# Output projection in three token passes, sample attention last, and later ada units

## The edit

Six things. (1) The output projection goes through three token parts: tokens 0-511 forward through the 16 output chunks, then tokens 512-767 and the sample tokens backward, then tokens 768-1023 forward. Two slots that held weight units of their own go; four units are loaded a second time. (2) x comes through ten chunk buffers in place of six, of which three served the first half. (3) Residual, second norm and modulation follow per part: part 0's residual is issued under pass 2, its modulation and part 1's residual under pass 3. (4) The FFN's first slice is ordered part 0, part 1 with the sample, part 2. (5) The sample's four attention slots come last, and their norm under the first pass of the projection. (6) In the input projection no ada unit follows weight units 1 to 3; twelve follow units 4 to 12, two of them after each of units 9 to 11.

```diff
...
-    WX = [sb("WX%d" % i, 11792 + 2048 * i, [UNITW], BF16) for i in range(4)]
+    WX = [sb("WX%d" % i, 11792 + 2048 * i, [UNITW], BF16) for i in range(2)]
+    xc = [sb("xc%d" % i, 16144 + 512 * i, [512]) for i in range(10)]
+    xC = sb("xC", 21264, [16, TS])
...
-    xc = [sb("xc%d" % i, o, [512]) for i, o in enumerate((19984, 20496, 21008, 16144, 16656, 17168))]
...
+    ADA_AFTER = {4: (16,), 5: (17,), 6: (18,), 7: (19,), 8: (20,), 9: (21, 22), 10: (23, 24), 11: (25, 26), 12: (27,)}
+    RINGU = [("a", n_) for n_ in range(16)]
+    for w_ in range(1, 13):
+        RINGU += [("i", w_)] + [("a", n_) for n_ in ADA_AFTER.get(w_, ())]
+    RINGU += [("a", n_) for n_ in range(28, 42)] + [("o", u_) for u_ in range(4)]
 
     def pos_ada(n):
-        return n if n < 16 else 17 + 2 * (n - 16) if n < 28 else 40 + n - 28
+        return RINGU.index(("a", n))
 
     def pos_in(w):
-        return 14 + 2 * w
-
-    def pos_wo(i):
-        return 54 + i
+        return RINGU.index(("i", w))
+
+
+
+    WGRP = [(0, 512), (512, 256), (768, 256), (TP, TS)]
+    WOJ = [(m_, 0) for m_ in range(16)] + [(m_, g_) for m_ in range(15, -1, -1) for g_ in (1, 3)] + [(m_, 2) for m_ in range(16)]
+    PART = [(0, 512), (512, 256), (768, 256)]
+
+    def wo_done(p, u):
+
+        return (2 * (u + 1), 16 + 4 * (8 - u), 48 + 2 * (u + 1))[p]
+
+
+    WOL = [(0, None), (1, None), (2, None), (3, None), (4, None), (5, None), (6, (0, 0)), (7, (0, 1)), (1, (1, 7)), (0, (1, 6)),
+           (6, (2, 0)), (7, (2, 1))]
...
-    SLOTS = [("s", i_, 0) for i_ in range(4)] + [("p", qb_, m_) for qb_ in range(8) for m_ in range(4)]
-    NS = len(SLOTS)
+    SLOTS = [("p", qb_, m_) for qb_ in range(8) for m_ in range(4)] + [("s", i_, 0) for i_ in range(4)]
...
+    X1S = [{k_: [i_ for i_ in range(16) if i_ * 5 // 8 + off_ == k_] for k_ in range(16)} for off_ in (1,)]
+    RS2 = {0: range(0, 4), 1: range(4, 8), 4: range(8, 12), 5: range(12, 16)}
+    MD1 = {2: range(0, 8), 3: range(8, 16)}
...
+    F1J = [(j_, (0, 512)) for j_ in range(8)] + [(j_, g_) for j_ in range(8) for g_ in ((512, 256), (TP, TS))] + [(j_, (768, 256)) for j_ in range(8)]
+    F1J += [(j_, g_) for j_ in range(8, 64) for g_ in GROUPS]
+    F1B = [0] + [32 + 24 * i_ for i_ in range(8)]
...
+        for i in range(10):
+            e.dma_start(out=xc[i], in_=xT[i * 128:(i + 1) * 128, 0:512]).then_inc(ld_xc[i], 16)
         e.dma_start(out=xC, in_=xT[:, TP:TM].rearrange("(k p) t -> p k t", p=128)).then_inc(ld_xC, 16)
-        for i in range(32):
-            kc, sl = i % 16, XCS[i]
-            o = 512 * (i // 16)
-            if XCP[i] is not None:
-                e.wait_ge(rs_x, XCP[i] + 1)
-            if sl >= 3:
-                e.wait_ge(wo_mm, 48)
-            e.dma_start(out=xc[sl], in_=xT[kc * 128:(kc + 1) * 128, o:o + 512]).then_inc(ld_xc[sl], 16)
+        for i in range(10, 48):
+            kc, (o, n) = i % 16, PART[i // 16]
+            e.wait_ge(rs_x, i - 9)
+            e.dma_start(out=xc[i % 10][:, 0:n], in_=xT[kc * 128:(kc + 1) * 128, o:o + n]).then_inc(ld_xc[i % 10], 16)
...
+        for i in range(6, 12):
+            u, (p, w) = WOL[i]
+            e.wait_ge(wo_mm, wo_done(p, w))
+            e.dma_start(out=ring[WOS[i]], in_=wout_d[u], max_dma_last_dim=4096).then_inc(ld_ring[WOS[i]], 16)
...
+        e.wait_ge(at_pv, NS)
+        e.tensor_tensor(OSG.rearrange("p c (b t) -> p c b t", t=4), ps[5].rearrange("p (b c t) -> p c b t", b=16, c=8),
+                        gA.unsqueeze(2).unsqueeze(3).broadcast_to([128, 8, 16, 4]), ALU.mult).then_inc(sm_g, 1)
+        e.wait_ge(sm_ra, 1)
+        e.tensor_tensor(MTA[:, 8, :, 0:TS], OSG, RAs.unsqueeze(1).broadcast_to([128, 8, TS]), ALU.mult).then_inc(sm_mt, 1)
...
+        e.wait_ge(cst2, 2)
+        e.wait_ge(rb3_a, 1)
+        modulate2(0)
+        modulate2(1)
+        e.wait_ge(rb2_a, 2)
+        for i in range(16):
+            residual(16 + i)
+            if i < 14:
+                modulate2(2 + i)
...
+        for k in range(16):
+            out_evict(16 + 2 * k)
+            out_evict(17 + 2 * k)
+            for i in X1S[0].get(k, ()):
+                x1_square(i)
         e.wait_ge(wo_ss, 48)
         e.wait_ge(rs_d, 16)
+        scale(RB2, 1, rb2_l, rb2_a)
+        e.wait_ge(x1_ss, 16)
+        scale(RB3, 0, rb3_l, rb3_a)
+        for k in range(16):
+            out_evict(48 + k)
+            if k == 0:
+                modulate2(0)
+                modulate2(1)
+            else:
+                if k < 15:
+                    modulate2(k + 1)
+                x1_square(15 + k)
...
+        for k in range(16):
+            for it in (16 + 2 * k, 17 + 2 * k):
+                if it == 17:
+                    e.wait_ge(sm_mt, 1)
+                out_group(it)
+                wo_sumsq(it - 2)
+            for i in X1S[0].get(k - 3, ()):
+                x1_sumsq(i)
+        for k in range(16):
+            out_group(48 + k)
+            wo_sumsq(46 + k)
+            if k >= 4:
+                x1_sumsq(12 + k)
...
+        e.wait_ge(md_a, 16)
+        for G in range(8):
             ffn1(G)
             if G == 0:
-                wo_sumsq(46)
-                wo_sumsq(47)
-            if G % 2 == 1 and 1 <= G // 2 < 7:
-                for kc in RSB[G // 2 - 1]:
-                    x1_sumsq(16 + kc)
+                wo_sumsq(62)
+                wo_sumsq(63)
+                for i in range(28, 30):
+                    x1_sumsq(i)
+            if G == 1:
+                for i in range(30, 32):
+                    x1_sumsq(i)
+                e.wait_ge(x1_sqc, 1)
+                for kc in range(16):
+                    x = e.matmul(ps[6][:, 256:320], ones_b, sqC[:, kc, :], start=False, stop=kc == 15)
+                x.then_inc(x1_ssc, 1)
+            for i in RS2.get(G - 2, ()):
+                x1_sumsq(32 + i)
         e.wait_ge(md_a, 32)
-        for G in range(16, 24):
+        e.wait_ge(md_d, 2)
+        for G in range(8, 24):
+            ffn1(G)
...
+        e.wait_ge(md_a, 48)
+        for G in range(24, 32):
             ffn1(G)
         for g in range(8):
             if g < 6:
                 ffn_ada(g)
             if g < 7:
-                for G in range(24 * g + 24, 24 * g + 48):
+                for G in range(F1B[g + 1], F1B[g + 2]):
...
```

More of the change, by code:

```diff
@@ L187, in build_program @@
     ada_order = [u for i in range(8) for u in (i, 8 + i)] + list(range(16, 48))
+    ADA_AFTER = {4: (16,), 5: (17,), 6: (18,), 7: (19,), 8: (20,), 9: (21, 22), 10: (23, 24), 11: (25, 26), 12: (27,)}
[3 more added lines that the diff above has]
+    RINGU += [("a", n_) for n_ in range(28, 42)] + [("o", u_) for u_ in range(4)]
     def pos_ada(n):
-        return n if n < 16 else 17 + 2 * (n - 16) if n < 28 else 40 + n - 28
+        return RINGU.index(("a", n))
     def pos_in(w):
-        return 14 + 2 * w
-    def pos_wo(i):
-        return 54 + i
+        return RINGU.index(("i", w))
[6 more added lines that the diff above has]
+           (6, (2, 0)), (7, (2, 1))]
+    WOS, WON, WO_AT = [], [], {}
+    wo_slot = {}
+    for i_, (u_, w_) in enumerate(WOL):
+        sl_ = (pos_ada(41) + 1 + u_) % 4 if i_ < 4 else i_ if i_ < 6 else wo_slot[w_[1]]
+        wo_slot[u_] = sl_
+        WOS.append(sl_)
+        WON.append((pos_ada(41) + 1 + u_) // 4 + 1 if i_ < 4 else 1 if i_ < 6 else 1 + max(WON[k_] for k_ in range(i_) if WOS[k_] == sl_))
+    for p_, us_ in enumerate((range(8), range(7, -1, -1), range(8))):
+        for u_ in us_:
+            upto = {0: 8, 1: 10, 2: 12}[p_]
+            WO_AT[(p_, u_)] = max(k_ for k_ in range(upto) if WOL[k_][0] == u_)
     ld_c = sem("ld_c")
@@ L230, in build_program @@
     wo_mm, wo_o, wo_sq, wo_ss = sem("wo_mm"), sem("wo_o"), sem("wo_sq"), sem("wo_ss")
-    ld_wx, ld_xc, ld_xC = [sem("ld_wx%d" % i) for i in range(4)], [sem("ld_xc%d" % i) for i in range(6)], sem("ld_xC")
+    ld_wx, ld_xc, ld_xC = [sem("ld_wx%d" % i) for i in range(2)], [sem("ld_xc%d" % i) for i in range(10)], sem("ld_xC")
     rb2_l, rb2_a, rb3_l, rb3_a = sem("rb2_l"), sem("rb2_a"), sem("rb3_l"), sem("rb3_a")
@@ L262, in mx_before @@
     def mx_before(t):
[L264 to L282, removed]
+        return 4 * min(t, NP) + 2 * max(0, t - NP)
+    X1S = [{k_: [i_ for i_ in range(16) if i_ * 5 // 8 + off_ == k_] for k_ in range(16)} for off_ in (1,)]
+    RS2 = {0: range(0, 4), 1: range(4, 8), 4: range(8, 12), 5: range(12, 16)}
+    MD1 = {2: range(0, 8), 3: range(8, 16)}
     TAIL = [(0, 512), (512, 384), (896, 192)]
     LAG = 4
-    FSEQ = [(1, G) for G in range(24)]
+    F1J = [(j_, (0, 512)) for j_ in range(8)] + [(j_, g_) for j_ in range(8) for g_ in ((512, 256), (TP, TS))] + [(j_, (768, 256)) for j_ in range(8)]
+    F1J += [(j_, g_) for j_ in range(8, 64) for g_ in GROUPS]
+    F1B = [0] + [32 + 24 * i_ for i_ in range(8)]
+    FSEQ = [(1, G) for G in range(32)]
     for g_ in range(8):
@@ L292, in build_program @@
         if g_ < 7:
-            FSEQ += [(1, G) for G in range(24 * (g_ + 1), 24 * (g_ + 2))]
```

(223 more changed lines are left out.)

205 lines of the change are left out of this document (81 added, 124 removed).

## The computation

```python
sh_m, sc_m, gt_m, sh_f, sc_f, gt_f = adaln_params(c, w_ada, b_ada)      # silu(c) @ w_ada + b_ada
h = rmsnorm(x, g_pre_mix) * (1 + sc_m) + sh_m
q, k, v, gu, gv = jnp.split(h @ w_in, SPLITS, axis=-1)
attn_out = attend(q, k, v)                                              # window 128, sinks, T5 bias
gmlp_out, v_rows = gmlp_spatial_gate(jax.nn.gelu(gu), jax.nn.gelu(gv), gmlp_w_s, gmlp_b_s, gmlp_v_gain)
merged = jnp.concatenate([rmsnorm(attn_out, g_attn_out), rmsnorm(gmlp_out, g_gmlp_out)], axis=-1)
x = x + gt_m * rmsnorm(merged @ w_out, g_post_mix)
h = rmsnorm(x, g_pre_ff) * (1 + sc_f) + sh_f
f = jnp.square(jax.nn.relu(h @ w_ff1)) @ w_ff2
x = x + gt_f * rmsnorm(f, g_post_ff)
```

## The kernel as it stood

| what | value |
|---|---|
| time, median of 3 runs | 1729.37 us (1726.84 to 1940.75) |
| profiled execution | 1733.68 us, span of the slowest core 1732.0 us |
| spans of the 8 cores | 1717.2 to 1732.0 us |
| mean granted TensorE clock | 0.920 to 0.924 |
| TensorE busy | 1487.4 us, 86% of the span |
| VectorE busy | 600.3 us, 35% |
| ScalarE busy | 430.7 us, 25% |
| GpSimd busy | 152.3 us, 9% |

### Its profile

The page is one execution under the profiler, slowest core; times in us unless marked ns, Lnnn a source line. Parts: engine busy times, 40 slices in busy tenths (PEclk is TensorE's granted clock), DMA queues, the critical chain, the costliest instruction groups (busy, mean ns, idle before and its releaser), DMA issues.

```text
span 1732.0 us, 30295 instructions; the slowest of 8 cores (1717.2 to 1732.0 us)
## 1 busy us (share of the span) xinstructions
PE 1487.4 (86%) x11348; PEld 814.5 (47%) x11348; DVE 600.3 (35%) x1462; ACT 430.7 (25%) x903; POOL 152.3 (9%) x196
## 2 busy tenths in 40 slices
PE   2346889988667988769999999999999999999982
PEld 1134777545454533324444444444444444444442
DVE  0051035346983034641101331332422423323353
ACT  2342123344663335341231001001011010010132
POOL 1010123010000000000000000000000000000034
PEclk9987989995556999989999999999999999999996
DMA  9999987876755457548445445454454454444049
GB/s 208 220 164 160 177 143 114 141 115 111 119 99 95 83 137 167 158 70 143 73 74 98 74 72 94 73 88 71 69 97 74 74 98 74 74 73 74 1 68 139
DMA packets 98766, 184.38 MB, mean 106 GB/s; under 512 B 10128, under 2 KB 17152, under 8 KB 98624
## 3 DMA queue, kind: packets, MB, share of 16 engines
q0 software_dynamic: 77488, 149.43, 53.4%
q1 hardware_dynamic: 14464, 24.09, 5.4%
q10 hardware_dynamic: 6672, 8.92, 1.4%
HBM read 304.54 MB, written 18.31 MB: 186 GB/s over the span
## 4 chain that ended last, share of the span: by engine, by line
PE 72%; DMA 11%; DVE 7%; issue 4%; ACT 2%; SPq 1%; DVEq 0%; another core or an unknown queue 0%; POOL 0%; POOLq 0%; ACTq 0%
PE ps L1428 27%; PE ps L1416 26%; PE ps L1219 6%; PE ps L1366 5%; DMA ring<-wada_u 5%; PE ps L1226 4%; DVE S L666 2%; DMA XT<-xT 2%; DMA xc<-xT 2%; DMA ring<-win_u 2%; DVE OT L748 1%; PE ps L1131 1%; DVE OT L745 1%; PE ps L1441 0%; SPq L354 0%
## 5 line engine op out<-in xcount | busy, mean ns | idle before, releaser
L1428 PE MATMUL ps<-HID,fring 128*128 128x512 bf16 (+3 forms) x3072 | 482.2, 318 | 0.0
L1428 PEld LDWEIGHTS ps<-HID,fring 128*128 128x128 bf16 x3072 | 238.6, 98 | 236.7 <-issue 1.6
L1416 PE MATMUL ps<-MTA,fring 128*128 128x512 bf16 (+1 forms) x1536 | 270.4, 320 | 18.0 <-ACT GU L1030 18.0
L1416 PE MATMUL ps<-GU,fring 128*128 128x512 bf16 (+1 forms) x1536 | 268.1, 318 | 0.0
L818 DVE TENSOR_TENSOR ACC<-ps,ACC 128x512 f32<-128x512 f32 (+2 forms) x336 | 170.9, 533 | 241.1 <-PE ps L1428 241.1
L1071 ACT ACTIVATE rl<-ps 128x512 f32<-128x512 f32 (+1 forms) x192 | 83.7, 470 | 665.9 <-PE ps L1416 665.0
L793 DVE TENSOR_TENSOR HID<-rl 128x512 bf16<-128x512 f32 (+1 forms) x192 | 97.3, 535 | 370.6 <-ACT rl L1071 370.6
L1416 PEld LDWEIGHTS ps<-MTA,fring 128*128 128x128 bf16 x1536 | 119.9, 98 | 141.8 <-issue 21.6
L1416 PEld LDWEIGHTS ps<-GU,fring 128*128 128x128 bf16 x1536 | 119.9, 98 | 122.0 <-issue 2.1
L1219 PE MATMUL ps<-ring,HT 128*128 128x256 bf16 (+1 forms) x1008 | 116.4, 279 | 12.3 <-DMA ring<-win_u 10.1
L453 POOL DMA_DIRECT2D fring<-wff_u x64 | 47.4, 741 | 820.2 <-PE ps L1428 364.2
(11 more groups left out here) (197 smaller groups left out, 1168.2 us busy)
## 6 DMA issues: line engine op xcount, KB each, us to landing
fring<-wff_u POOLq DMA_DIRECT2D x64, 1024.0 KB, 8.5
ring<-wada_u POOLq DMA_DIRECT2D x42, 1024.0 KB, 16.3
ring<-win_u POOLq DMA_DIRECT2D x12, 1024.0 KB, 12.2
XT<-xT SPq DMA_DIRECT2D x16, 608.0 KB, 35.6
xc<-xT SPq DMA_DIRECT2D x32, 256.0 KB, 6.1
yT<-OT ACTq DMA_DIRECT2D x32, 256.0 KB, 5.2
fring<-wada_u POOLq DMA_DIRECT2D x6, 1024.0 KB, 8.3
ring<-wout_u POOLq DMA_DIRECT2D x4, 1024.0 KB, 8.8
```

The source lines that it names most:

```text
L1416: i = e.matmul(ps[FBANK[(1, G)]][:, 0:n], w[:, kc, j % 2, :], tiles_of(MTA if kc < 8 else MTG, kc % 8, gi), start=kc == 0, stop=kc == 15)
L1428: i = e.matmul(ps[FBANK[(2, G)]][:, 0:n], w[:, k8, (m % 4) * 128:(m % 4 + 1) * 128], HID[:, (g * 8 + k8) % 16, o:o + n], start=k8 == 0, st ...
```

## On the chip

Change in run time: -1.3%.

The time fell from 1729.84 us (median of 4 runs, 1726.84 to 1940.75) to 1720.32 us (median of 4 runs, 1705.53 to 1736.93); the ratio is 0.9868 with a 95% interval of 0.9840 to 0.9897. So about 23 us were gained. A second set of runs on another chip gave 1704.27 us (1701.39 to 1704.74), a ratio of 0.9848 (0.9828 to 0.9869), or 26 us. The profiled execution took 1705.53 us, its slowest core spans 1703.8 us, 28.2 us less than in the profile before.

A forecast was written before the change was run, and what follows sets the result against it. TensorE was taken to bound the rearranged stretches, though often idle there, with ScalarE tight in the last pass. Gains of 28 + 7 + 9 = 44 us took 1729 to 1685 us, range 1663 to 1706.

The forecast's parts named there:

- 28 us term: Output projection to FFN's first slice: three passes hide residual and modulation; 26 us gained, perhaps 30, entered as 28.
- The rival, saturated DMA engines: FFN's first slice, follow-up theory: weight units fill the DMA engines; moving the store shrinks it under 5 us; no chance given.
- strongest way to slower: Output projection: four reloaded weight units and x traffic collide, low clock follows; 50 us new waits, near 1737 us; slower 0.05.
- The passes: Output projection: each part's residual and modulation run under the next pass; last-pass group about 1.95 us on ScalarE, TensorE 1.87.
- Ada shift: Input projection: three ada units fewer remove most of a 10 us weight wait, partly returning in q's stretch; gain 7 us.
- Sample's attention last: Attention: hides the final prompt norm, transpose and copy, and the sample's norm under the projection's first pass; gain 9 us.
- the last two terms: Input projection's later ada units, 7 us, and sample's attention last, 9 us.

## Afterwards

### Why the forecast of 44 us came out as 23

**The main cause: one store of short rows blocked ScalarE.** The forecast had 28 us gained from the start of the output projection to the end of the FFN's first slice; there the time fell from 248.7 to 242.0 us, 7 us. The new order issues the sample's x1 store (512 KB in 2,048 rows of 256 bytes) on ScalarE's queue right at the start of the FFN and stores of x1 chunks straight behind it. The next issue of a DMA on ScalarE took 18.8 us, in which ScalarE made no squares and no ReLUs; TensorE, whose next FFN matmuls come behind the sums of those squares in its program, worked 13.9 of 30 us. With this one store moved behind the first slice the kernel took 1694.8 us, 0.9773 (0.9754 to 0.9792) of before instead of 0.9848 to 0.9868: about 13 to 16 us were lost there, and the first slice took 85.9 us instead of 102.6. In that kernel the same two stages took 227.8 us, so 21 of the 28 us came. With a transfer of the same bytes in 256 rows of 2 KB in its place the longest issue was 2.1 us, and the profiled execution took 1688.7 us. In the kernel before, the same store was issued at 672.3 us, the next one 35 us later, and it landed in 7.7 us (23.6 after); no issue waited behind it. The step that failed is the 28 us term: it counted ScalarE's computing per group (1.95 us) and put the time of its DMA issues at nothing, and one of them took 18.8 us. How many short rows the queue takes before an issue blocks, and whether it would block with DMA engines that are less full, no run shows.

The Trainium skill, "DMA: Bandwidth & Descriptors", section "Issuing engines are not separate DMA queues", says that issuing from several engines saves only the initiation, "which is usually small relative to the DMA itself". Here it was as small as said as a rule (median 0.34 us of 48 stores), and 18.8 us in one; the measurement decides. The same page of the Trainium skill, section "Why small descriptors are slow (HBM only)", gives a fixed cost for each small piece; with 2 KB rows in their place the longest issue was 2.1 us, which agrees in direction, but no run here measured that cost by itself.

**The rival, saturated DMA engines, was not enough by itself.** The forecast's strongest way to slower had the four reloaded weight units and the x traffic collide and 50 us of new waits. The DMA share did reach 1.08. But with the repeated loads cut to a sliver the long issue was still 17.7 us (at a DMA share of 1.06) and the kernel took 0.9824 (0.9806 to 0.9842) of before; and with the store moved the share was 1.06 while TensorE worked 27.3 of 30 us. The weights' own lateness cost TensorE 5.8 us in the whole of the projection and the first slice, up to the second slice's first matmul (three waits for a unit).

**The passes went as forecast.** Residual and modulation went under the passes: TensorE was busy 43.4 of 44 and 30.9 of 34 us in passes 2 and 3, at full clock, and the whole projection fell by 14.6 us. In pass 3 a group took 1.96 us (copies at 654.70 and 656.66 us); the forecast had 1.95 us, but from ScalarE as the bound, and it was TensorE with the residual's sum added: ScalarE waited 0.30 us for it in each group. Its half-width copies took 372 ns, where the forecast had estimated 0.37 us. The prompt's chunks no longer held anything up: VectorE waited 4.0 us for them, before it was 23.7.

**The first slice itself was judged too short even without the block.** With the store moved it still took 85.9 us, for about 60 us of matmul time at full clock (the second slice's matmuls, which do the same work, take 59.0). Its granted clock was 0.88. TensorE's waits there were 7.0 us for squares of the residual (4.8 for the first square of tokens 768-1023, at the end of a chain of 256-column pieces on VectorE and ScalarE), 5.5 us for weight units and 3.9 us for a ReLU. How the excess divides between clock, chain and weights wasn't tried.

**Ada shift: right in place, wrong in size.** The forecast gave the twelve ada units' later places 7 us, from a 10 us wait for weights near 210 us less something returned in the stretch of the q units. With the ada units put back in the new kernel the input stage took 220.4 us against 216.7, and the total hardly moved (0.9868 against 0.9868 and 0.9848; with the store moved, 0.9773 with and without the shift). The rest of the change had already left only 5.7 us of the 10 to remove. The shift removed these and brought 5.6 us at the q units; what it gained is a wait of 2.5 us of TensorE for ScalarE's copy of V, and 1.8 us less busy time.

**Sample's attention last: right, and larger than forecast.** The forecast said 9 us, for hiding the last prompt block's norm, transpose and copy, and the sample's norm. Attention fell by 7.0 us; TensorE had stood idle 4.8 and 1.7 us for that norm and copy before, and they now lie beside the sample's slots. The forecast left out another gain: before, TensorE waited 5.6 us for the copy of the sample's queries ahead of attention, and prompt scores, which now come first, don't need it. These are part of the 9 us by which the input stage was shorter than before even with the ada units in their old places (229.5 against 220.4). Its waits for weight units also fell, from 10.1 to 5.7 us, and why isn't shown. All this is read from traces; the order of attention wasn't undone alone.

Together the last two terms gave 19.8 us in their stages where the forecast had 16, so part of what the first slice lost was made up by gains that the forecast hadn't named.

### What to carry to other kernels

A DMA issue is part of the issuing engine's program: when a transfer splits into thousands of short rows and others follow at once while the DMA engines are full, the engine may stand still, and everything that waits on that engine with it. Put such a store where the issuing engine has nothing urgent behind it; moving it here was worth 13 to 16 us, where the whole change had brought 23 to 26. When work is pulled together to close gaps, look at what used the gaps before: in the old kernel the same store had 35 us until the next, and the DMA share fell to 0.00 from 680 to 692 us.

### What the runs showed of the hardware

- The issue of a DMA on ScalarE took 0.34 us as a rule and 18.8, 17.7, 15.5 and 15.1 us behind a store of 2,048 rows of 256 bytes while the DMA engines were full. In the kernel before the same store, with 35 us until the next, was issued in 0.39 us, and no issue in the projection or the first slice was over 0.39 us. With 256 rows of 2 KB the longest was 2.1 us. SyncE's issues within the 18.8 us took 0.33 us each.
- After the 11.8 us that TensorE stood idle, its next 8 matmuls of 512 columns took 3.57 us against 1.89, at a granted clock of 0.50; over the 30 us the granted clock was 0.78. With the store moved it was 0.89 in that stretch.
- With a DMA share of 1.06 TensorE was busy 27.3 of 30 us (at a granted clock of 0.89): full DMA engines did not by themselves keep it idle.
